# Down matrices by output block behind the last gate/up slabs, and four more modulation slabs on VectorE

## The chip, the cores and the metric

The kernel runs on the 8 NeuronCores of one Trainium2 chip. Every core runs the same program on its own tokens: cores 0 and 4 take the two latent sequences, the other six share the sixteen prompts. No core talks to another. The metric is the device time in microseconds (us) of the slowest core; before the change its median over 3 runs is 1312.68 us (1311.31 to 1312.77).

## What is computed

Two trunk layers. Each is a SwiGLU feed-forward block (FFN), a mixer, and a second FFN; so there are four FFNs, called FFN 0 to FFN 3 here (`fi` in the code). Layer 0's mixer is attention beside a recurrent unit, layer 1's is a two-dimensional DFT.

```python
def swiglu(h, w_gate, w_up, w_down):
    return (jax.nn.silu(h @ w_gate) * (h @ w_up)) @ w_down
...
        mod = (s_cond @ prm['w_ada'][l] + prm['b_ada'][l]).reshape(-1, N_MOD, D_MODEL)
        hh = modulate(rms_norm(x, g[0]), mod[:, 0], mod[:, 1])
        x = x + 0.5 * mod[:, 2][:, None, :] * swiglu(hh, prm['ffn1_gate'][l], prm['ffn1_up'][l], prm['ffn1_down'][l])
```

The model width is 1024, the hidden width of an FFN 2816 (22 blocks of 128), and a core has 1024 tokens, worked in two halves `t` of 512. The modulation `mod` is a vector-matrix product with a 1024 x 9216 matrix in each layer; it is cut into 18 slabs of 512 columns, named (layer, slab), as (0, 8).

## The kernel before

Weights lie in HBM as float32 and become bfloat16 on the way in, in DMAs that GpSimd (POOL) issues. A ring of four slots (`RING`) takes slabs of 1024 KB (the size after the cast): 11 gate/up slabs for each FFN (two hidden blocks, gate and up), the modulation slabs, and the mixers' weights. `WD` holds one FFN's whole down matrix, 5632 KB, loaded in 11 chunks of 512 KB, two hidden blocks each.

An FFN has two stages. In the **gate/up stage** TensorE (PE) works through 44 pairs, numbered 0 to 43: a pair is one hidden block for one token half, 8 matmuls of gate and 8 of up (`mm8`, L376 to L381). ScalarE takes the silu, VectorE multiplies it with the up product into `HID` (`hidden`). From pair 16 (FFN 0) or 8 (FFNs 1 to 3) on, a gate/up slab serves four consecutive pairs: slab 6 is first needed by pair 24, slab 7 by pair 28, slab 8 by 32, slab 9 by 36, slab 10 by 40. In the **down stage** 16 output blocks (two halves `t` of eight blocks `d`) of 22 matmuls each follow (L454), and VectorE adds each to `X`.

A modulation slab is turned into 512 numbers in one of two ways. `ada` (PE, L383 to L392) does 32 matmuls of one column on the slab itself. `ada_add` (VectorE) multiplies its eight chunks with the condition and sums them, two chunks after each of four pairs, and `ada_sum` (PE, L394 to L401) then does 8 one-column matmuls. `ADA_GU` gives the pair at which such a sum begins in the gate/up stage, `ADA_DN` the output block in the down stage; in FFN 0's down stage the slabs go through `ada`, in the later ones through `ada_add`.

What orders the loads is one list. `pool_program` goes through it in order, and each load first waits until the slab that held its slot is given up (`given_up`): a gate/up slab after the last pair that reads it, a summed modulation slab after VectorE's eighth chunk. The slot is chosen at build time as the one given up first. GpSimd waits in order, so a load that waits holds back all that stand behind it.

```python
ADA_DN = {0: {0: (0, 8), 2: (0, 9), 4: (0, 6), 6: (0, 7)},
...
            e.dma_start(out=WD[:, 2 * i:2 * i + 2, :], in_=wdn_d[fi][:, 2 * i:2 * i + 2, :]).then_inc(s_wd, 16)
...
            q.wait_ge(s_wd, 16 * NG * (fi + 1))
```

Before, the down chunks stand behind gate/up slabs 3 to 7 (FFN 0) and 1 to 9 (the others) in `ffn` of the POOL program, and PE waits for all of them once, ahead of the down stage. In FFN 2 the first chunk waits until FFN 1's down stage has ended (`s_dn` 32), in FFN 3 until the DFT has (`s_fm` 26).

Of the kernel before, what the change touches and what calls it, by code (L numbers as in the profile page):

```python
# [8 lines left out]
BF16 = mybir.dt.bfloat16  # L9
# [24 lines left out]
for _n in LEAD:  # L34
# [4 lines left out]


ADA_PRO = [(0, 2), (0, 3), (0, 0), (0, 1)]
ADA_GU = {0: {14: (0, 4), 20: (0, 5)},
          1: {10: (0, 16), 15: (0, 17), 20: (1, 2), 25: (1, 3), 30: (1, 0), 35: (1, 1)},
          2: {8: (1, 8), 16: (1, 9), 24: (1, 6), 32: (1, 7), 36: (1, 10)},
          3: {8: (1, 16), 16: (1, 17)}}
ADA_DN = {0: {0: (0, 8), 2: (0, 9), 4: (0, 6), 6: (0, 7)},
          1: {0: (1, 4), 3: (1, 5)},
          2: {0: (1, 11), 3: (1, 14)},
          3: {}}
# [4 lines left out]
for _fi in range(4):  # L54
    ADA_ORDER += [ADA_GU[_fi][p] for p in sorted(ADA_GU[_fi])]
    ADA_ORDER += [ADA_DN[_fi][p] for p in sorted(ADA_DN[_fi])]
    if _fi == 0:
        ADA_ORDER += ADA_MIX
    if _fi == 2:
# [109 lines left out]
def build():  # L169
# [3 lines left out]
    def din(name, shape, dt=F32):  # L173
        return nc.dram_tensor(name, list(shape), dt, kind="ExternalInput").ap()
# [4 lines left out]
    xin = din("xin", [2, 128, 8, 512])  # L179
    par_d = din("par", [128, NPAR])  # L180
    wgu_d = din("wgu", [4, NG, 128, 16, 256])
    wdn_d = din("wdn", [4, 128, NF, D])
    wada_d = din("wada", [2, 18, 128, 8, 512])
    win_d = din("win", [5, 128, 8, 512])
    wout_d = din("wout", [2, 2, 128, 8, 512])
# [13 lines left out]
    def sb(name, shape, dt):  # L199
        return es.enter_context(nc.sbuf_tensor(name, list(shape), dt))  # L200
# [1 line left out]
    X = sb("X", [128, 2, 8, 512], F32)  # L202
    H = sb("H", [128, 8, T], BF16)
    HID = sb("HID", [128, NF, T], BF16)
    WD = sb("WD", [128, NF, D], BF16)
    RING = sb("RING", [128, SLOTS, 16, 256], BF16)
    SCR = sb("SCR", [128, 30 * 512], BF16)
    ONESB = sb("ONESB", [128, 128], BF16)
# [11 lines left out]
    PS = [PP[i // 2][:, (i % 2) * 512:(i % 2) * 512 + 512] for i in range(8)]  # L220
# [10 lines left out]

    scr = SCR[:]
    hid = HID[:].rearrange("p f t -> p (f t)")
    wdr = WD[:].rearrange("p f t -> p (f t)")


    SQ = view(scr, 0, [8, 512], BF16)
# [42 lines left out]
    def sem(name):  # L280
        return es.enter_context(nc.semaphore(name))

    def tk(t):
        return slice(t * 512, (t + 1) * 512)
# [28 lines left out]
    def wm(jj, j):  # L313
# [3 lines left out]
    s_par, s_sb2, s_cs, s_ft, s_bd = sem("par_in"), sem("sbias_in"), sem("cs1_in"), sem("dft_in"), sem("bd_in")  # L317
    s_x = [sem("x_in0"), sem("x_in1")]
    s_ring = [sem(f"ring_in{i}") for i in range(SLOTS)]
    s_wd = sem("wd_in")  # L320
    s_ctx = sem("ctx_in")

    s_dsu, s_asu, s_one = sem("dve_setup"), sem("act_setup"), sem("v_ones")
# [4 lines left out]
    s_gm, s_um, s_sg, s_hid, s_dn, s_xup = (sem("gate_mm"), sem("up_mm"), sem("silu"), sem("hid"),  # L328
                                            sem("down_mm"), sem("x_ffn"))
# [40 lines left out]
    def pe_program(e):  # L370
        q = Eng(e)
# [48 lines left out]
        def ffn(fi):  # L420
            l, sub = fi // 2, (fi % 2) * 2
            b1 = NORM[l, sub] + 1
            for p, (f, t) in enumerate(PAIRS[fi]):
                pair = fi * NP + p
                filled(("f", fi, f // 2))
                w = RING[:, SLOT["f", fi, f // 2]]
                cols = slice((f % 2) * 128, (f % 2) * 128 + 128)
                pg = (pair % 2) * 2
                q.wait_ge(s_sg, pair - 1)
                mm8(PS[pg], w[:, 0:8], cols, t, s_gm, 8 * (b1 - 1 + t))  # L430
                if p == 0 and fi in (1, 3):
                    for c in range(6, 8):
                        ss(b1, c)
                q.wait_ge(s_hid, pair - 1)
                mm8(PS[pg + 1], w[:, 8:16], cols, t, s_um)
                if p == 4 and fi == 0:
                    for c in range(8):
                        ss(b1, c)
                if p == 0 and fi == 2:
                    ss_added(b1)  # L440
                if p - 6 in ADA_GU[fi]:
                    q.wait_ge(s_rs, 2 * b1 + 1)
                    ada_sum(*ADA_GU[fi][p - 6])
            q.wait_ge(s_wd, 16 * NG * (fi + 1))
            nb = NORM[(0, 1) if fi == 0 else (1, 0) if fi == 1 else (1, 1)] if fi < 3 else None
            for t in range(2):
                for d in range(8):
                    g = fi * 16 + t * 8 + d
                    q.wait_ge(s_xup, g - 1)
                    if fi == 1 and g < 18:  # L450
                        q.wait_ge(s_ox, 16)
                    for f in range(NF):
                        q.wait_ge(s_hid, fi * NP + POS[fi][f, t] + 1)
                        ins = e.matmul(PS[4 + g % 2], WD[:, f, d * 128:(d + 1) * 128], HID[:, f, tk(t)],  # L454
                                       start=f == 0, stop=f == NF - 1)
                    ins.then_inc(s_dn, 1)
                    if fi < 3:
                        if t == 0 and fi == 0 and d in ADA_DN[fi]:
                            ada(*ADA_DN[fi][d])
                        if t == 0 and fi > 0 and d - 4 in ADA_DN[fi]:  # L460
                            ada_sum(*ADA_DN[fi][d - 4])
                        if d == 0 and t == 1:
                            ss_added(nb)
# [1023 lines left out]
    def pool_program(e):  # L1487
        q = Eng(e)
# [14 lines left out]
                src, dst = wout_d[use[1], use[2]], slab(use)  # L1503
            e.dma_start(out=dst, in_=src).then_inc(s_ring[s], 16)  # L1504

        def load_down(fi, i):

            if fi == 1:
                q.wait_ge(s_yb, 4)
            elif fi == 2:  # L1510
                q.wait_ge(s_dn, 32)
            elif fi == 3:
                q.wait_ge(s_fm, 26)
            e.dma_start(out=WD[:, 2 * i:2 * i + 2, :], in_=wdn_d[fi][:, 2 * i:2 * i + 2, :]).then_inc(s_wd, 16)  # L1514

        def ffn(fi):
            for use in ffn_uses(fi):
                load(use)
                if fi == 0 and use[0] == "f" and 3 <= use[2] < 8:
                    for i in ((0, 1, 2, 3), (4, 5), (6, 7), (8, 9), (10,))[use[2] - 3]:  # L1520
                        load_down(fi, i)
                    if use[2] == 7:
                        e.dma_start(out=BD[:], in_=bd_d).then_inc(s_bd, 16)
                if fi > 0 and use[0] == "f" and 1 <= use[2] < 10:
                    for i in ((0,), (1,), (2,), (3,), (4,), (5,), (6,), (7, 8), (9, 10))[use[2] - 1]:
                        load_down(fi, i)

        for use in ada_uses(ADA_PRO):
            load(use)
# [200 lines left out]
def make_in_maps(inputs, cores):  # L1730
    f = lambda a: np.asarray(a, dtype=np.float32)
    ca = np.ascontiguousarray
# [9 lines left out]
    shared = {"cs1": consts["cs1"]}  # L1742
    wgu = []
    for l in range(2):
        for k in ("ffn1", "ffn2"):
            g, u = tiled(f(inputs[k + "_gate"])[l], 256), tiled(f(inputs[k + "_up"])[l], 256)
            wgu.append(np.concatenate([g, u], axis=2))
    shared["wgu"] = ca(np.stack(wgu))
    shared["wdn"] = ca(np.stack([f(inputs[k + "_down"])[l].reshape(NF, 128, D).transpose(1, 0, 2)
                                 for l in range(2) for k in ("ffn1", "ffn2")]))  # L1750
    shared["wada"] = ca(np.stack([tiled(f(inputs["w_ada"])[l], 512) for l in range(2)]))
    w = f(inputs["w_in"])[0]
# [87 lines left out]
```

## Time and profile before

| what | us |
|---|---|
| median of 3 runs | 1312.68 |
| the profiled execution, slowest core (core 5) | 1310.1 |
| the other cores of it | 1302.9 to 1309.8 |
| PE busy, of the span | 1209.4 (92%) |
| VectorE (DVE) busy | 557.4 (43%) |
| ScalarE (ACT) busy | 422.4 (32%) |
| GpSimd (POOL) busy | 118.4 (9%) |

The span runs from the first to the last instruction of the core; the runs' median lies 2.6 us above it. All times "at" in this text are us from the span's start. An idle time in square brackets stands ahead of the row's instruction, with what ended it. A DMA's time to landing counts from its issue to the arrival of its last byte's semaphore, the wait in the queue included. KB of a DMA are those that land (bfloat16); it reads twice as many.

### The profile page before, as it was taken

Reading aid. Unit: us, or ns where it says so; the run is one execution under the profiler, and the core shown is the slowest. Engines: PE = TensorE matmul, PEld = TensorE weight load, DVE = VectorE, ACT = ScalarE, POOL = GpSimd, SP = SyncE. Lnnn points to the kernel's source line nnn. Section 1 sums busy time; section 2 is a strip of 40 time slices with the busy share of each in tenths; the row PEclk is TensorE's granted clock in tenths of the full one; section 3 lists DMA queues with packets and bytes.
Section 4 is the critical chain, followed back from the end, with each engine's and each line's share of the span. In section 5 each row is a group of like instructions: output and inputs, shape, how many; then the busy total and the mean of one; then the engine's idle time right before and its main releaser. Section 6 shows DMA issues by size and latency. Waiting matters only on the chain.

```text
span 1310.1 us, 17497 instructions; the slowest of 8 cores (1302.9 to 1310.1 us)
## 1 busy us (share of the span) xinstructions
PE 1209.4 (92%) x6414; PEld 562.1 (43%) x6414; DVE 557.4 (43%) x840; ACT 422.4 (32%) x602; POOL 118.4 (9%) x170
## 2 busy tenths in 40 slices
PE   1599999998796789999899999999997999999999
PEld 0244444443343344444344444444444544444444
DVE  1133321345986655355536443445644353422111
ACT  3351111237777775411111341111134254111100
POOL 1001000011342010001100000100000000010000
PEclk9999999999899889999999999999997999999999
DMA  9979965405436178599991059998316335993011
GB/s 177 200 118 159 168 116 101 93 10 99 99 59 108 37 122 145 92 140 151 171 156 34 1 97 153 149 171 152 68 33 168 58 64 90 158 152 68 17 57 57
DMA packets 27938, 139.75 MB, mean 107 GB/s; under 512 B 5072, under 2 KB 5328, under 8 KB 15952
## 3 DMA queue, kind: packets, MB, share of 16 engines
q0 software_dynamic: 22096, 121.12, 56.1%
q1 hardware_dynamic: 5760, 17.52, 4.0%
q8 instruction: 53, 0.87, 0.3%
q14 instruction: 29, 0.24, 0.1%
HBM read 251.33 MB, written 8.40 MB: 198 GB/s over the span
## 4 chain that ended last, share of the span: by engine, by line
PE 81%; DMA 9%; ACT 5%; DVE 3%; issue 2%; POOL 0%; ACTq 0%; DVEq 0%; POOLq 0%
PE pp L380 43%; PE pp L454 23%; DMA RING<-wgu 6%; PE pp L483 4%; DMA RING<-wada 2%; PE pp L745 2%; ACT SCR L808 2%; PE pp L633 1%; PE pp L616 1%; PE pp L507 1%; PE pp L619 1%; PE pp L553 1%; PE pp L532 1%; ACT H L808 1%; PE pp L390 1%
## 5 line engine op out<-in xcount | busy, mean ns | idle before, releaser
L380 PE MATMUL pp<-H,RING 128*128 128x512 bf16 x2880 | 632.7, 381 | 17.9 <-DMA RING<-wgu 11.8
L380 PEld LDWEIGHTS pp<-H,RING 128*128 128x128 bf16 x2880 | 281.5, 98 | 359.8 <-issue 29.9
L808 ACT ACTIVATE SCR<-pp 128x512 f32<-128x512 f32 (+2 forms) x230 | 154.6, 674 | 515.6 <-PE pp L380 472.4
L454 PE MATMUL pp<-HID,WD 128*128 128x512 bf16 x1408 | 306.3, 379 | 0.0
L1045 DVE TENSOR_TENSOR HID<-SCR,pp 128x512 bf16<-128x512 f32 x176 | 121.0, 688 | 362.8 <-PE pp L380 357.3
L454 PEld LDWEIGHTS pp<-HID,WD 128*128 128x128 bf16 x1408 | 137.1, 98 | 164.3
L1048 DVE SCALAR_TENSOR_TENSOR X<-pp,COEF,X 128x512 f32<-128x512 f32 x96 | 71.9, 751 | 215.6 <-PE pp L454 191.5
L808 ACT ACTIVATE SCR<-X 128x512 bf16<-128x512 f32 (+1 forms) x96 | 58.9, 627 | 220.6 <-DVE X L1048 187.1
L1048 DVE SCALAR_TENSOR_TENSOR SCR<-RING,SCF,SCR 128x512 f32<-128x512 bf16 x133 | 99.6, 749 | 8.7 <-DVE SCR L1048 0.5
L808 ACT ACTIVATE H<-SCR,MOD,COEF 128x512 bf16<-128x512 f32 x96 | 71.8, 805 | 21.4 <-DVE MOD L1045 15.0
L1045 DVE TENSOR_TENSOR SCR<-X,SCR 128x512 f32<-128x512 f32 x96 | 62.2, 686 | 20.9 <-ACT SCR L808 19.3
L1504 POOL DMA_DIRECT2D RING<-wgu x44 | 23.5, 534 | 394.1 <-PE pp L380 255.0
L390 PE MATMUL pp<-SC,RING 128*128 128x1 bf16 x544 | 16.4, 164 | 37.5 <-DMA RING<-wada 34.0
L1504 POOL DMA_DIRECT2D RING<-wada x36 | 19.7, 550 | 315.9 <-PE pp L380 225.6
L1045 DVE TENSOR_TENSOR SCR<-SCR 128x512 f32<-128x512 f32 (+1 forms) x61 | 41.9, 687 | 4.8 <-ACT SCR L808 2.5
L616 PE MATMUL pp<-RING,SB 128*128 128x256 bf16 x160 | 27.7, 302 | 17.5 <-DVE HID L1330 10.8
L483 PE MATMUL pp<-H,RING 128*128 128x512 bf16 x160 | 39.4, 379 | 0.0
L633 PE MATMUL pp<-SCR,HID 128*128 128x256 bf16 x224 | 36.9, 292 | 0.0
L1514 POOL DMA_DIRECT2D WD<-wdn x44 | 23.5, 538 | 114.7 <-PE pp L454 76.1
L390 PEld LDWEIGHTS pp<-SC,RING 128*128 128x128 bf16 x544 | 16.1, 99 | 40.6 <-issue 39.0
L619 PE MATMUL pp<-HID 64*128 64x256 bf16 x224 | 23.9, 297 | 9.4 <-ACT SCR L808 9.4
L808 ACT ACT_TABLE_LOAD x22 | 28.2, 1283 | 12.0 <-DMA PAR<-par 4.0
(108 smaller groups left out, 658.6 us busy)
## 6 DMA issues: line engine op xcount, KB each, us to landing
RING<-wgu POOLq DMA_DIRECT2D x44, 1024.0 KB, 14.9
RING<-wada POOLq DMA_DIRECT2D x36, 1024.0 KB, 11.8
WD<-wdn POOLq DMA_DIRECT2D x44, 512.0 KB, 17.5
RING<-win POOLq DMA_DIRECT2D x5, 1024.0 KB, 9.0
X<-xin SPq DMA_DIRECT2D x2, 2048.0 KB, 17.0
RING<-wout POOLq DMA_DIRECT2D x4, 1024.0 KB, 10.7
yout<-X SPq DMA_DIRECT2D x16, 256.0 KB, 2.0
RING<-btab POOLq DMA_DIRECT2D x4, 896.0 KB, 8.2
```

The source lines that it names most:

```text
L380: ins = e.matmul(out, wv[:, k, cols], H[:, k, tk(t)], start=k == 0, stop=k == 7)
L390: ins = e.matmul(PS[ADA_PS.get((l, s), 7)][:, cc:cc + 1], w[:, k, cc * 128:(cc + 1) * 128], SC[:, k:k + 1], start=k == 0, stop=k == 7)
L454: ins = e.matmul(PS[4 + g % 2], WD[:, f, d * 128:(d + 1) * 128], HID[:, f, tk(t)], start=f == 0, stop=f == NF - 1)
L483: ins = e.matmul(PS[OUT_PS[o]], w[:, k, (d % 4) * 128:(d % 4) * 128 + 128], mixed_rows(l, k, t), start=k == 0, stop=k == 7)
L616: e.matmul(S[:, h, a, :], SB2[:, own, :], tb[:, h, var, i0 * 64:(i0 + 4) * 64], start=a == 0, stop=False)
L619: ins = e.matmul(S[:, h, a, :], keys(j, h, jt), Qb[h * 64:h * 64 + 64, j % 2, c * 256:(c + 1) * 256], start=a == 0 and not local, stop=a == 1)
L633: ins = e.matmul(PS[4 + ci % 2][:, h * 256:(h + 1) * 256], Vz[:, jt, j, h * 64:h * 64 + 128], EB[n % 3][:, h, a, :], start=first and a == ...
L745: ins = e.matmul(PP[i % 2][:, tk(part)], AB[:, tt, g, part * 128:(part + 1) * 128], tab[:, tt, tk(tb)], start=tt == 0, stop=tt == 7)
L808: return e.activation(out=out, in_=in_, func=func, **kw)
L1045: return e.tensor_tensor(out=out, in0=in0, in1=in1, op=op)
L1048: return e.scalar_tensor_tensor(out=out, in0=in0, scalar=scalar, in1=in1, op0=op0, op1=op1)
L1504: e.dma_start(out=dst, in_=src).then_inc(s_ring[s], 16)
```

## The change

It does three things. The down matrix is laid out by output block `d` (in HBM, in `WD`, and in the matmul's operand), and is loaded in 8 blocks of 704 KB with a semaphore each; output block `d` waits for its own block alone. The blocks are issued two each behind gate/up slabs 7, 8, 9 and 10, in all four FFNs. And modulation slabs (0, 8), (0, 9), (0, 6) and (0, 7) leave FFN 0's down stage: they join (0, 4) and (0, 5) as sums over chunks on VectorE in FFN 0's gate/up stage, which now begin at pairs 13, 18, 23, 28, 33 and 37.

```diff
--- before.py
+++ after.py
@@ -39,11 +39,11 @@
 
 
 ADA_PRO = [(0, 2), (0, 3), (0, 0), (0, 1)]
-ADA_GU = {0: {14: (0, 4), 20: (0, 5)},
+ADA_GU = {0: {13: (0, 4), 18: (0, 5), 23: (0, 8), 28: (0, 9), 33: (0, 6), 37: (0, 7)},
           1: {10: (0, 16), 15: (0, 17), 20: (1, 2), 25: (1, 3), 30: (1, 0), 35: (1, 1)},
           2: {8: (1, 8), 16: (1, 9), 24: (1, 6), 32: (1, 7), 36: (1, 10)},
           3: {8: (1, 16), 16: (1, 17)}}
-ADA_DN = {0: {0: (0, 8), 2: (0, 9), 4: (0, 6), 6: (0, 7)},
+ADA_DN = {0: {},
           1: {0: (1, 4), 3: (1, 5)},
           2: {0: (1, 11), 3: (1, 14)},
           3: {}}
@@ -179,7 +179,7 @@
     xin = din("xin", [2, 128, 8, 512])
     par_d = din("par", [128, NPAR])
     wgu_d = din("wgu", [4, NG, 128, 16, 256])
-    wdn_d = din("wdn", [4, 128, NF, D])
+    wdn_d = din("wdn", [4, 8, 128, NF, 128])
     wada_d = din("wada", [2, 18, 128, 8, 512])
     win_d = din("win", [5, 128, 8, 512])
     wout_d = din("wout", [2, 2, 128, 8, 512])
@@ -202,7 +202,7 @@
     X = sb("X", [128, 2, 8, 512], F32)
     H = sb("H", [128, 8, T], BF16)
     HID = sb("HID", [128, NF, T], BF16)
-    WD = sb("WD", [128, NF, D], BF16)
+    WD = sb("WD", [128, 8, NF, 128], BF16)
     RING = sb("RING", [128, SLOTS, 16, 256], BF16)
     SCR = sb("SCR", [128, 30 * 512], BF16)
     ONESB = sb("ONESB", [128, 128], BF16)
@@ -231,7 +231,7 @@
 
     scr = SCR[:]
     hid = HID[:].rearrange("p f t -> p (f t)")
-    wdr = WD[:].rearrange("p f t -> p (f t)")
+    wdr = WD[:].rearrange("p d f n -> p (d f n)")
 
 
     SQ = view(scr, 0, [8, 512], BF16)
@@ -317,7 +317,7 @@
     s_par, s_sb2, s_cs, s_ft, s_bd = sem("par_in"), sem("sbias_in"), sem("cs1_in"), sem("dft_in"), sem("bd_in")
     s_x = [sem("x_in0"), sem("x_in1")]
     s_ring = [sem(f"ring_in{i}") for i in range(SLOTS)]
-    s_wd = sem("wd_in")
+    s_wd = [sem(f"wd_in{d}") for d in range(8)]
     s_ctx = sem("ctx_in")
 
     s_dsu, s_asu, s_one = sem("dve_setup"), sem("act_setup"), sem("v_ones")
@@ -441,17 +441,17 @@
                 if p - 6 in ADA_GU[fi]:
                     q.wait_ge(s_rs, 2 * b1 + 1)
                     ada_sum(*ADA_GU[fi][p - 6])
-            q.wait_ge(s_wd, 16 * NG * (fi + 1))
             nb = NORM[(0, 1) if fi == 0 else (1, 0) if fi == 1 else (1, 1)] if fi < 3 else None
             for t in range(2):
                 for d in range(8):
                     g = fi * 16 + t * 8 + d
                     q.wait_ge(s_xup, g - 1)
+                    q.wait_ge(s_wd[d], 16 * (fi + 1))
                     if fi == 1 and g < 18:
                         q.wait_ge(s_ox, 16)
                     for f in range(NF):
                         q.wait_ge(s_hid, fi * NP + POS[fi][f, t] + 1)
-                        ins = e.matmul(PS[4 + g % 2], WD[:, f, d * 128:(d + 1) * 128], HID[:, f, tk(t)],
+                        ins = e.matmul(PS[4 + g % 2], WD[:, d, f, :], HID[:, f, tk(t)],
                                        start=f == 0, stop=f == NF - 1)
                     ins.then_inc(s_dn, 1)
                     if fi < 3:
@@ -1503,27 +1503,24 @@
                 src, dst = wout_d[use[1], use[2]], slab(use)
             e.dma_start(out=dst, in_=src).then_inc(s_ring[s], 16)
 
-        def load_down(fi, i):
+        def load_down(fi, d):
 
             if fi == 1:
                 q.wait_ge(s_yb, 4)
             elif fi == 2:
-                q.wait_ge(s_dn, 32)
+                q.wait_ge(s_dn, 25 + d)
             elif fi == 3:
                 q.wait_ge(s_fm, 26)
-            e.dma_start(out=WD[:, 2 * i:2 * i + 2, :], in_=wdn_d[fi][:, 2 * i:2 * i + 2, :]).then_inc(s_wd, 16)
+            e.dma_start(out=WD[:, d], in_=wdn_d[fi, d]).then_inc(s_wd[d], 16)
 
         def ffn(fi):
             for use in ffn_uses(fi):
                 load(use)
-                if fi == 0 and use[0] == "f" and 3 <= use[2] < 8:
-                    for i in ((0, 1, 2, 3), (4, 5), (6, 7), (8, 9), (10,))[use[2] - 3]:
-                        load_down(fi, i)
-                    if use[2] == 7:
+                if use[0] == "f" and use[2] >= 7:
+                    for d in range(2 * (use[2] - 7), 2 * (use[2] - 7) + 2):
+                        load_down(fi, d)
+                    if fi == 0 and use[2] == 10:
                         e.dma_start(out=BD[:], in_=bd_d).then_inc(s_bd, 16)
-                if fi > 0 and use[0] == "f" and 1 <= use[2] < 10:
-                    for i in ((0,), (1,), (2,), (3,), (4,), (5,), (6,), (7, 8), (9, 10))[use[2] - 1]:
-                        load_down(fi, i)
 
         for use in ada_uses(ADA_PRO):
             load(use)
@@ -1746,7 +1743,7 @@
             g, u = tiled(f(inputs[k + "_gate"])[l], 256), tiled(f(inputs[k + "_up"])[l], 256)
             wgu.append(np.concatenate([g, u], axis=2))
     shared["wgu"] = ca(np.stack(wgu))
-    shared["wdn"] = ca(np.stack([f(inputs[k + "_down"])[l].reshape(NF, 128, D).transpose(1, 0, 2)
+    shared["wdn"] = ca(np.stack([f(inputs[k + "_down"])[l].reshape(NF, 128, 8, 128).transpose(2, 1, 0, 3)
                                  for l in range(2) for k in ("ffn1", "ffn2")]))
     shared["wada"] = ca(np.stack([tiled(f(inputs["w_ada"])[l], 512) for l in range(2)]))
     w = f(inputs["w_in"])[0]
```

On GpSimd, in FFN 0's gate/up stage, from gate/up slab 6 to the end of the stage. `RING<-wgu` is a gate/up slab, `RING<-wada` a modulation slab, `WD<-wdn` a part of the down matrix; `up_mm` is PE's count of pairs, `ada_sum` VectorE's count of chunks. Before, slabs 6 to 10 and the four modulation slabs of the down stage:

```order
L1504 DMA RING<-wgu 128x4096 [waits ada_sum]
L1514 DMA WD<-wdn 128x2048 x2
L1504 DMA RING<-wgu 128x4096 [waits up_mm]
L1514 DMA WD<-wdn 128x2048
L1523 DMA BD<-bd 128x2048
L1504 DMA RING<-wgu 128x4096 [waits up_mm]
L1504 DMA RING<-wgu 128x4096 [waits ada_sum]
L1504 DMA RING<-wgu 128x4096 [waits up_mm]
L1504 DMA RING<-wada 128x4096 [waits up_mm] x4
```

The same stretch with the change: slab 6, slab 7, and from there two blocks and a modulation slab between each two gate/up slabs.

```order
L1504 DMA RING<-wgu 128x4096 [waits up_mm]
L1504 DMA RING<-wgu 128x4096 [waits ada_sum]
L1514 DMA WD<-wdn 128x2816 x2
L1504 DMA RING<-wada 128x4096 [waits up_mm]
L1504 DMA RING<-wgu 128x4096 [waits up_mm]
L1514 DMA WD<-wdn 128x2816 x2
L1504 DMA RING<-wada 128x4096 [waits ada_sum]
L1504 DMA RING<-wgu 128x4096 [waits up_mm]
L1514 DMA WD<-wdn 128x2816 x2
L1504 DMA RING<-wada 128x4096 [waits ada_sum]
L1504 DMA RING<-wgu 128x4096 [waits up_mm]
L1514 DMA WD<-wdn 128x2816 x2
```

Between slab 7 and slab 10 there now stand six blocks and three modulation slabs, where there stood one chunk and the small matrix `BD`; and slab 7 waits for a sum on VectorE, where it waited for a pair.

On PE, FFN 0's down stage (L454) with the modulation (L390) between its blocks. Before:

```order
L454 MATMUL pp<-HID,WD 128x512 x22
L390 MATMUL pp<-SC,RING 128x1 x32
L454 MATMUL pp<-HID,WD 128x512 x44
L390 MATMUL pp<-SC,RING 128x1 x32
L454 MATMUL pp<-HID,WD 128x512 x44
L390 MATMUL pp<-SC,RING 128x1 x32
```

With the change the four groups of 32 are gone (L418 is a norm's sum; L507 belongs to the mixer):

```order
L400 MATMUL pp<-ONESB,SCR 128x1
L454 MATMUL pp<-HID,WD 128x512 x198
L418 MATMUL pp<-SCR,ONESB 128x512
L454 MATMUL pp<-HID,WD 128x512 x154
L507 MATMUL pp<-H,RING 128x512 x16
```

In their place there are four more groups of 8 (L399, L400) in the gate/up stage.

On GpSimd, FFN 2 from slab 7 to slab 10 with the change:

```order
L1504 DMA RING<-wgu 128x4096 [waits ada_sum]
L1514 DMA WD<-wdn 128x2816 [waits down_mm] x2
L1504 DMA RING<-wgu 128x4096 [waits up_mm]
L1514 DMA WD<-wdn 128x2816 [waits down_mm] x2
L1504 DMA RING<-wada 128x4096 [waits up_mm]
L1504 DMA RING<-wgu 128x4096 [waits ada_sum]
L1514 DMA WD<-wdn 128x2816 [waits down_mm] x2
L1504 DMA RING<-wada 128x4096 [waits up_mm]
L1504 DMA RING<-wgu 128x4096 [waits up_mm]
L1514 DMA WD<-wdn 128x2816 [waits down_mm] x2
```

Before, five chunks (2560 KB) stood between slab 7 and slab 10 of this FFN; now six blocks do (4224 KB), and two more behind slab 10. The two modulation slabs stood there before. FFN 1 has two in this stretch too, (1, 0) ahead of slab 8 and (1, 1) ahead of slab 9; FFN 3 has none.

## Rows read from the trace of the kernel before

**Rows 1.** The page's head, and the DMA engines' busy tenths in 40 slices.

```profile
span 1310.1 us, 17497 instructions; the slowest of 8 cores (1302.9 to 1310.1 us)
DMA  9979965405436178599991059998316335993011
```

**Rows 2.** The page's chain that ended last, by line.

```profile
PE pp L380 43%; PE pp L454 23%; DMA RING<-wgu 6%; PE pp L483 4%; DMA RING<-wada 2%; PE pp L745 2%; ACT SCR L808 2%; PE pp L633 1%; PE pp L616 1%; PE pp L507 1%; PE pp L619 1%; PE pp L553 1%; PE pp L532 1%; ACT H L808 1%; PE pp L390 1%
```

**Rows 3.** Waits of PE, whole span: us in total, times, longest.

```profile
PE pp L380 <- DMA RING<-wgu: 11.8, 5, 4.6
```

**Rows 4.** Timeline of PE in FFN 0: start, us, what, [idle before].

```profile
138.35 12.13 PE L380 MATMUL pp<-H,RING 128*128 128x512 bf16 x48 [2.45 <-DMA RING<-wgu]
...
150.53 58.87 PE L380 MATMUL pp<-H,RING 128*128 128x512 bf16 x272
209.23 4.91 PE L454 MATMUL pp<-HID,WD 128*128 128x512 bf16 x22
213.98 0.94 PE L390 MATMUL pp<-SC,RING 128*128 128x1 bf16 x32
214.78 9.66 PE L454 MATMUL pp<-HID,WD 128*128 128x512 bf16 x44
```

**Rows 5.** Stretches: busy us of PE, PEld, DVE, ACT, POOL; PEclk, DMA share, GB/s.

```profile
100.00:120.00 20.00, 20.00 (x94) 9.01 (x93) 10.18 (x16) 3.18 (x6) 3.71 (x7) 1.00 1.01 154
...
140.00:160.00 20.00, 20.00 (x97) 9.01 (x96) 4.71 (x9) 3.52 (x6) 1.06 (x2) 0.96 1.03 168
```

**Rows 6.** Stretch just behind FFN 1's last wait for a slab, same columns.

```profile
653.60:660.50 6.90, 4.71 (x12) 1.72 (x13) 0.00 (x0) 0.60 (x1) 0.00 (x0) 0.51 1.04 172
```

**Rows 7.** Timeline of POOL in FFN 0: slabs 6 and 7 are issued.

```profile
117.84 0.53 POOL L1504 DMA_DIRECT2D RING<-wgu  x1 [8.69 <-DVE SCR L1048]
...
122.44 0.54 POOL L1504 DMA_DIRECT2D RING<-wgu  x1 [3.01 <-PE pp L380]
```

**Rows 8.** The page's DMA issues: KB each, median us to landing.

```profile
WD<-wdn POOLq DMA_DIRECT2D x44, 512.0 KB, 17.5
RING<-win POOLq DMA_DIRECT2D x5, 1024.0 KB, 9.0
```

**Rows 9.** Timeline of DVE in FFN 0: products, then two chunks of a sum.

```profile
108.19 0.69 DVE L1045 TENSOR_TENSOR HID<-SCR,pp 128x512 bf16<-128x512 f32 x1 [1.50 <-PE pp L380]
108.79 1.60 DVE L1048 SCALAR_TENSOR_TENSOR SCR<-RING,SCF,SCR 128x512 f32<-128x512 bf16 x2
```

**Rows 10.** Timeline of PE in FFN 1: pairs 28, 32, 36 and the down stage.

```profile
622.06 13.97 PE L380 MATMUL pp<-H,RING 128*128 128x512 bf16 x64 [0.50 <-DMA RING<-wgu]
637.21 13.97 PE L380 MATMUL pp<-H,RING 128*128 128x512 bf16 x64 [1.00 <-DMA RING<-wgu]
655.79 5.92 PE L380 MATMUL pp<-H,RING 128*128 128x512 bf16 x16 [4.60 <-DMA RING<-wgu]
...
686.11 23.91 PE L454 MATMUL pp<-HID,WD 128*128 128x512 bf16 x110
```

**Rows 11.** Timeline of POOL in FFN 1: slab 7 is issued.

```profile
608.09 0.53 POOL L1504 DMA_DIRECT2D RING<-wgu  x1 [12.25 <-PE pp L380]
```

**Rows 12.** Timeline of PE in FFN 2: pairs 31 to 38, and the down stage.

```profile
870.84 27.79 PE L380 MATMUL pp<-H,RING 128*128 128x512 bf16 x128
...
916.13 23.91 PE L454 MATMUL pp<-HID,WD 128*128 128x512 bf16 x110
```

**Rows 13.** POOL's slab 7 in FFN 2, by its tile in a window of its own.

```profile
L1504 POOL DMA_DIRECT2D RING<-wgu x1: 528/528/528, 835.5 to 835.5; - x1
...
DMA to landing us min/median/max: 15.0/15.0/15.0
```

**Rows 14.** The same of slab 7 in FFN 3, issued to an empty queue.

```profile
L1504 POOL DMA_DIRECT2D RING<-wgu x1: 528/528/528, 1148.4 to 1148.4; - x1
...
DMA to landing us min/median/max: 9.7/9.7/9.7
```

**Rows 15.** Timeline of PE: FFN 3's down stage begins.

```profile
1230.74 76.14 PE L454 MATMUL pp<-HID,WD 128*128 128x512 bf16 x352
```

## The prediction

> **What bounds the kernel now.** I read the page's head and its chain of waits first. PE's own matmuls make up most of the chain, the gate/up matmuls (L380) 43% and the down matmuls (L454) 23%; the largest thing on it that is no computation is the gate/up slabs' DMA, 6% [rows 2]. The page's row of DMA shows these engines at 9 tenths in long stretches [rows 1]. So the question is which transfers PE waits for. The list of PE's waits answers it: after the start, 11.8 us in 5 waits for slabs [rows 3]. Then I read the timeline of PE around them, and beside it that of POOL, which issues the loads in one fixed order.
>
> Three things in those rows carry the argument. A pair takes 58.70 / 17 = 3.45 us at full clock (from 150.53 to 209.23, 272 matmuls [rows 4]). The DMA queue serves in the order of issue and at a fixed pace by bytes: in FFN 1, slab 7 is there at 622.06 less some 0.24 us, slab 8 at 637.21, slab 9 at 655.79, with 2560 KB and 3072 KB moved in between [rows 10], which is 6.06 and 6.19 us for 1024 KB; the 168 GB/s of a full stretch is 6.24 [rows 5]. I take 6.2 us for a slab, gate/up or modulation, and 4.26 us for a 704 KB block. And a wait of 2 to 5 us costs more than itself: after the 4.60 us wait 16 matmuls took 5.92 us instead of 3.45 [rows 10], in a stretch whose granted clock was 0.51, the lower level of 1.2 GHz [rows 6]; after the 2.45 us wait 48 took 12.13 instead of 10.36 [rows 4]. I count 2.5 us after a long wait and 1.8 after a short one.
>
> **FFN 0.** Slab 7 now takes the slot of modulation slab (0, 5), whose sum begins at pair 18. Before, the sum begun at pair 14 gave its slot up for a load issued at 117.84 [rows 7]. Four pairs later is 131.65, against 122.44 for slab 7 before [rows 7]. The queue is empty then, so it lands 9.7 us later, as slab 7 of FFN 3 did [rows 14], at 141.35. From here every load that follows is issued before the one ahead of it is through: each is released by a pair some 14 us after the last, and the queue has over 20 us of work for that time. So the landings are a sum: two blocks (8.5), slab (0, 9) (6.2) and slab 8 (6.2) end at 162.25; two blocks, (0, 6) and slab 9 at 183.15; two blocks, (0, 7) and slab 10 at 204.05.
>
> PE needs them as follows. Slab 6 loses the wait of 2.45 us, since three chunks that stood ahead of it are gone and it goes out with the release at 122.44; pair 24 begins at 138.35 - 2.45 = 135.9. Pair 32 is due at 163.9 (with 0.2 us for each sum on PE), so slab 8 is in time. Pair 36 is due at 177.9 and waits 5.5 us for slab 9, to 183.4. Pair 40 would follow at 199.9 (13.8 for four pairs, 0.2, 2.5 of clock) and waits 4.4 us, to 204.3. The stage ends at 204.3 + 13.8 + 0.2 + 2.5 = 220.8, against 209.23 [rows 4]: **+11.6**. VectorE waits about 5 us each for (0, 6) and (0, 7), which hides behind the same waits of PE. The sums themselves are free: two chunks take 1.60 us, and VectorE idles 1.50 us even in a pair that has them [rows 9]; that cover is gone only where a slab is late.
>
> The down stage gets back the four groups of 32 matmuls, 0.8 us each (from 213.98 to 214.78 [rows 4]; 4 x 0.78): **-3.1**. Blocks 6 and 7 land at 212.6, long before PE needs them, and the wait for each block costs nothing there.
>
> **FFN 1.** Slab 7 goes out at 608.09 as before [rows 11], now to an empty queue, and lands at 617.8. Blocks, (1, 0) and slab 8: 638.7; blocks, (1, 1) and slab 9: 659.6; blocks and slab 10: 674.3. Pair 32 is due at 635.7 (637.21 less the waits of 0.50 and 1.00 [rows 10], which end), and waits 3.2 us. Pair 36 is due at 654.7, clock included, and waits to 659.8, where it began at 655.79 [rows 10]. From there it is as before, a wait and a slow start, and slab 10 is in time at 676.3: **+4.0**.
>
> **FFN 2.** It had no wait. POOL no longer stands still until FFN 1's down stage has ended, so slab 2 and a modulation slab come earlier, but PE waited for neither: nothing. Slab 7 lands at 850.5 as before [rows 13]. Six blocks, (1, 7), (1, 10) and slabs 8 to 10 are 25.6 + 31.0 us: slab 10 lands at 907.1. Pair 40 is due four pairs before 916.13 [rows 12], at 902.3; it waits 5.0 us, part of it a pair early, through VectorE, for whom (1, 10) comes at 900.9. The row of eight pairs at 870.84 [rows 12] shows the stage running without a gap until there. End at 907.3 + 13.8 + 2.0 = 923.1 against 916.13: **+7.0**.
>
> **FFN 3.** Without modulation slabs in the stretch slab 10 lands at 1158.1 + 6 x 4.26 + 3 x 6.2 = 1202.3 [rows 14], and pair 40 is due at 1216.9, four pairs before 1230.74 [rows 15]: 0.
>
> Matmuls and weight loads read the same number of bytes from either layout; 32 DMAs instead of 44 spare POOL some issues, which nobody waits for. The sum is 11.6 - 3.1 + 4.0 + 7.0 = **+19.5 us** on a span of 1310.1, which makes 1329.6. The median of the runs stands 2.6 us above that execution, so 1312.7 + 19.5 = **1332.2**.
>
> **Bounds.** What the trace doesn't show is the pace with 704 KB blocks, the first landing, and the clock after each wait. Best: 6.06 us for 1024 KB [rows 10], 9.0 us for a load into an empty queue [rows 8], and no clock lost, as after the wait of 1.00 us [rows 10]; then FFN 0 comes to +3.9, FFN 1 to +0.2, FFN 2 to +3.8, in all +7.9, 1320.6. Worst: 154 instead of 168 GB/s over the first 20 us of each chain, as at 100 us [rows 5] (+1.7 each, 5.1), and half of the 6.9 us at low clock [rows 6] after each wait (+3.2): 1340.5. I stay near the middle, since blocks and slabs have the same form of rows.
>
> The queue's pace is also where the Trainium skill speaks. A slab's 6.2 us are 2 MB read from HBM, 338 GB/s. HBM Reference, in Specifications, gives a core about 358 GB/s when both cores of a pair stream, which would be an estimated 5.86 us for a slab; by that pace, with the rest as above, the sum would be about +11 and the time 1323.5. No full stretch here runs that fast, so I stay with the rows.
>
> **The rivals.** (1) *Slabs pass the blocks.* If the queue let a slab by that is issued after two blocks, every wait for slabs from FFN 0's pair 24 on would go: 2.45 + 1.8 in FFN 0, 0.5 + 1.0 + 4.6 + 2.5 in FFN 1, and 3.1 in the down stage, 1296.8. It decides once slab 10 of FFN 0 is there by 192, which needs 5.0 us for 1024 KB where 6.2 is seen. For it: the chunks moved away are just those that stand ahead of slabs that are late now. Against: in FFN 1 the step from slab 7 to slab 8 is 15.15 us, just what a chunk, a modulation slab and the slab itself take [rows 10]. I give it 0.08.
>
> (2) *A block costs by its rows, not by its bytes.* A block has 128 rows like a 512 KB chunk [rows 8]; at a chunk's 3.1 us the chains shorten by 7.0 us in FFNs 0 and 2 and by 4.6 at slab 9 of FFN 1. Then FFN 0 ends near +1 with the down stage, FFNs 1 and 2 near 0: about 1313. Against it, chunks and slabs have equal numbers of rows and the same price by bytes (6.06 and 6.19 above). 0.05.
>
> (3) *The change does not do what it says*: POOL's order shows that it does; the late slabs follow from that very order, so I give it nothing.
>
> **How the numbers follow.** A measurement here can tell 0.2%, 2.6 us, from no change. The late slabs, with all their bounds, lie above 1315: slower, 0.87. Rival 2 is "same", 0.05; rival 1 is faster, 0.08. The range holds the bounds, 1320.6 to 1340.5, and a few us on each side for bounds that miss together: 1316 to 1343; rivals 1 and 2 and the tails, some 2 in 10, stay out.
>
> **What would show it.** Right: in FFN 0, PE waits near pairs 36 and 40 (some 10 us in all) and none at pair 24, and the down stage begins near 221; in FFN 1 the waits remain, at 32 and 36; in FFN 2 a new one of about 5 us near pair 40; none in FFN 3; PE's waits for slabs near 26 us instead of 11.8; VectorE waits for modulation slabs. FFN 0's down stage is 3.1 us shorter. Wrong: no wait for slabs after pair 24 of FFN 0, or slabs that land ahead of blocks issued before them, or a step of under 5 us for 1024 KB.

## The result, and the profile after

The change makes the kernel slower: 1337.23 us (1336.48 to 1338.95 over 4 runs) against 1312.68 (3 runs), a ratio of 1.0192 with an interval of 1.0179 to 1.0205. The forecast was 1332.2 in a range of 1316 to 1343. Some executions of a version run longer, with one half of the chip (cores 0 to 3 or 4 to 7) at a lower granted clock; they are left out, and of e4_chunks below, whose trace is of such an execution, only cores of the other half are read. To compare with the experiments below, every version's ratio to the kernel before is taken times 1312.7; that puts the change at 1337.9.

The page's head of the kernel after, the PE and DMA tenths and its chain by line:

```profile
span 1334.6 us, 17412 instructions; the slowest of 8 cores (1324.7 to 1334.6 us)
...
DMA  9938999106334377467996106699814414679011
...
PE pp L380 42%; PE pp L454 23%; DMA RING<-wgu 9%; PE pp L483 3%; DMA RING<-wada 2%; PE pp L745 2%; ACT SCR L808 2%; PE pp L633 1%; PE pp L616 1%; PE pp L619 1%; PE pp L507 1%; PE pp L553 1%; PE pp L532 1%; ACT H L808 1%; ACT HID L808 1%
```

The slabs' DMA has grown from 6 to 9% of the chain [rows 2]. The waits of PE after the change (us in total, times, longest):

```profile
PE pp L380 <- DMA RING<-wgu: 29.1, 7, 7.3
...
PE pp L380 <- DVE HID L1045: 3.7, 1, 3.7
```

Where there were 11.8 us in 5 waits for slabs [rows 3], there are now 29.1 in 7, and one of 3.7 us for VectorE that is new. VectorE in turn waits for modulation slabs, 28.6 us in 6 waits where it was 5.6 in one before:

```profile
DVE SCR L1052 <- DMA RING<-wada: 28.6, 6, 8.5
```

FFN 0's gate/up stage on PE, from pair 32 on (start, us, what, [idle before]):

```profile
163.89 10.52 PE L380 MATMUL pp<-H,RING 128*128 128x512 bf16 x48 [1.16 <-DMA RING<-wgu]
174.46 3.61 PE L380 MATMUL pp<-H,RING 128*128 128x512 bf16 x16
184.59 15.99 PE L380 MATMUL pp<-H,RING 128*128 128x512 bf16 x64 [6.53 <-DMA RING<-wgu]
205.66 15.66 PE L380 MATMUL pp<-H,RING 128*128 128x512 bf16 x64 [4.89 <-DMA RING<-wgu]
221.36 42.89 PE L454 MATMUL pp<-HID,WD 128*128 128x512 bf16 x198
```

Three waits, for slabs 8, 9 and 10. Each of the two long ones is followed by 64 matmuls in 15.99 and 15.66 us, where such a row is 13.97 at full clock [rows 10]; the stretch behind the first shows the lower level of 1.2 GHz for part of the time, a granted clock of 0.66 in the mean over 7 us (columns as in rows 5):

```profile
184.00:191.00 7.00, 6.41 (x21) 2.55 (x22) 0.67 (x3) 0.60 (x1) 0.00 (x0) 0.66 1.04 177
```

The down stage that follows has no modulation in it: 198 matmuls run on without a break, and it takes 297.54 - 221.36 = 76.2 us up to the mixer's first matmul, where before it took 79.4 (209.23 [rows 4] to 288.62).

FFN 1 and FFN 2 on PE. In FFN 1 the waits are at pairs 32 and 36; in FFN 2 one inside pair 39, for VectorE, and one at pair 40:

```profile
652.87 15.67 PE L380 MATMUL pp<-H,RING 128*128 128x512 bf16 x64 [7.33 <-DMA RING<-wgu]
673.57 5.20 PE L380 MATMUL pp<-H,RING 128*128 128x512 bf16 x16 [5.03 <-DMA RING<-wgu]
...
703.18 23.91 PE L454 MATMUL pp<-HID,WD 128*128 128x512 bf16 x110
...
779.77 3.62 PE L380 MATMUL pp<-H,RING 128*128 128x512 bf16 x16
...
921.30 2.36 PE L380 MATMUL pp<-H,RING 128*128 128x512 bf16 x8 [3.68 <-DVE HID L1045]
924.92 12.72 PE L380 MATMUL pp<-H,RING 128*128 128x512 bf16 x48 [1.27 <-DMA RING<-wgu]
...
941.13 21.10 PE L454 MATMUL pp<-HID,WD 128*128 128x512 bf16 x97
```

Stage by stage, the slowest core of before (5) against that of after (6); FFN 1's first gate/up matmul is at 522.78 before and at 532.77 after, FFN 2's at 762.70 and 779.77, FFN 3's at 1077.07 and 1101.57:

| stage | before | after | difference | forecast |
|---|---|---|---|---|
| start to the end of FFN 0's gate/up stage | 209.23 | 221.36 | +12.1 | +11.6 |
| from there to FFN 1's first pair | 313.55 | 311.41 | -2.1 | -3.1 |
| FFN 1, gate/up | 163.33 | 170.41 | +7.1 | +4.0 |
| FFN 1, down | 76.59 | 76.59 | 0 | 0 |
| FFN 2, gate/up | 153.43 | 161.36 | +7.9 | +7.0 |
| FFN 2's down stage and mixer | 160.94 | 160.44 | -0.5 | 0 |
| FFN 3, gate/up | 153.67 | 153.67 | 0 | 0 |

The differences add to the 24.5 us by which the spans differ, 1334.6 against 1310.1. In the second row the down stage gained 3.2, as forecast; the rest of it, up to FFN 1's first pair, is 235.2 us against 234.2. Four of the versions below (e1_spread, e2_oldmod, e3_last, e5_one) have 234.9 to 236.8 there, so this 1 us does not go with the blocks' places.

### The profile page after: what moved, and what is told of

It is laid out like the page before. It is cut to its first block, busy times and chain, and to the rows that moved or that the text cites. A ratio compares the mean times of both kernels' runs of the same rounds, so it can differ in the third digit from the quotient of the medians.

```text
span 1334.6 us, 17412 instructions; the slowest of 8 cores (1324.7 to 1334.6 us)
## 1 busy us (share of the span) xinstructions
PE 1215.5 (91%) x6318; PEld 561.2 (42%) x6318; DVE 583.0 (44%) x880; ACT 422.3 (32%) x602; POOL 113.6 (9%) x158
## 4 chain that ended last, share of the span: by engine, by line
PE 79%; DMA 11%; ACT 4%; DVE 3%; issue 2%; POOL 0%; DVEq 0%; ACTq 0%; POOLq 0%
PE pp L380 42%; PE pp L454 23%; DMA RING<-wgu 9%; PE pp L483 3%; DMA RING<-wada 2%; PE pp L745 2%; ACT SCR L808 2%; PE pp L633 1%; PE pp L616 1%; PE pp L619 1%; PE pp L507 1%; PE pp L553 1%; PE pp L532 1%; ACT H L808 1%; ACT HID L808 1%
## 5 line engine op out<-in xcount | busy, mean ns | idle before, releaser
L380 PE MATMUL pp<-H,RING 128*128 128x512 bf16 x2880 | 639.4, 384 | 39.4 <-DMA RING<-wgu 29.1
L454 PE MATMUL pp<-HID,WD 128*128 128x512 bf16 x1408 | 305.7, 379 | 0.0
L454 PEld LDWEIGHTS pp<-HID,WD 128*128 128x128 bf16 x1408 | 137.3, 98 | 165.0
L1048 DVE SCALAR_TENSOR_TENSOR SCR<-RING,SCF,SCR 128x512 f32<-128x512 bf16 x161 | 120.6, 749 | 10.0
L1045 DVE TENSOR_TENSOR SCR<-SCR 128x512 f32<-128x512 f32 (+1 forms) x65 | 44.6, 686 | 4.9 <-ACT SCR L808 2.5
L390 PE MATMUL pp<-SC,RING 128*128 128x1 bf16 x416 | 12.5, 164 | 36.0 <-DMA RING<-wada 32.4
L483 PE MATMUL pp<-H,RING 128*128 128x512 bf16 x160 | 39.4, 379 | 0.0
L553 PE MATMUL pp<-H,RING 128*128 128x512 bf16 x128 | 32.0, 389 | 0.1
L390 PEld LDWEIGHTS pp<-SC,RING 128*128 128x128 bf16 x416 | 12.2, 99 | 38.2 <-issue 37.5
## 6 DMA issues: line engine op xcount, KB each, us to landing
RING<-win POOLq DMA_DIRECT2D x5, 1024.0 KB, 20.9
```

The source lines that it names most:

```text
L380: ins = e.matmul(out, wv[:, k, cols], H[:, k, tk(t)], start=k == 0, stop=k == 7)
L454: ins = e.matmul(PS[4 + g % 2], WD[:, d, f, :], HID[:, f, tk(t)], start=f == 0, stop=f == NF - 1)
L483: ins = e.matmul(PS[OUT_PS[o]], w[:, k, (d % 4) * 128:(d % 4) * 128 + 128], mixed_rows(l, k, t), start=k == 0, stop=k == 7)
L553: ins = e.matmul(PS[QK_PP[u] * 2 + half], w[:, k, c0:c0 + 128], H[:, k, tk(t)], start=k == 0, stop=k == 7)
L1045: return e.tensor_tensor(out=out, in0=in0, in1=in1, op=op)
L1048: return e.scalar_tensor_tensor(out=out, in0=in0, scalar=scalar, in1=in1, op0=op0, op1=op1)
```

## The experiments

Three theories were held against each other. **Q**: the loads stand in one queue that serves in order and at a price by bytes; slabs 8 to 10 are late because two blocks each were put ahead of them, in FFN 0 with four more modulation slabs. **L**: the layout by output block, or PE's eight waits instead of one, cost time. **M**: the four more sums are the loss, through VectorE and the slots of the ring.

**Blocks early and spread** (e1_spread). The layout, the semaphores and the six sums as in the change:

```diff
...
-                if use[0] == "f" and use[2] >= 7:
-                    for d in range(2 * (use[2] - 7), 2 * (use[2] - 7) + 2):
+                if use[0] == "f":
+                    for d in ({3: (0, 1, 2), 4: (3, 4), 5: (5,), 6: (6,), 7: (7,)}.get(use[2], ()) if fi == 0
+                              else (use[2] - 1,) if 1 <= use[2] <= 8 else ()):
```

> The blocks of 704 KB keep their layout and their own semaphores, and the six modulation sums stay, but the blocks go out early and spread: behind gate/up slabs 3 to 7 in FFN 0 (three, two, one, one, one) and one each behind slabs 1 to 8 in the others. Theory Q (the queue: slabs 8 to 10 are late because two blocks each stand ahead of them): FFN 1 and FFN 2 fall back to where they were before the change, FFN 2 without any wait; FFN 0 keeps waits of some 6 us near pairs 20 and 24, since its queue has four more slabs than before. In all 1315 us (1311 to 1319). Theory L (the layout by output block, or the eight waits of PE, cost time by themselves): stays over 1328. Theory M (the four more sums, through VectorE and the ring's slots, are the loss, not the blocks): FFN 0 keeps all its 15 us, FFN 1 and 2 keep theirs too, over 1328.

Measured: ratio 1.0013 (1.0002 to 1.0024), 1314.4 us. Two waits of FFN 0 and FFN 1 on PE:

```profile
128.44 15.79 PE L380 MATMUL pp<-H,RING 128*128 128x512 bf16 x63 [5.77 <-DMA RING<-wgu]
...
642.57 13.97 PE L380 MATMUL pp<-H,RING 128*128 128x512 bf16 x62 [2.20 <-DMA RING<-wgu]
659.58 3.61 PE L380 MATMUL pp<-H,RING 128*128 128x512 bf16 x16 [3.04 <-DMA RING<-wgu]
```

FFN 0's wait is 5.77 us and lies early, at pair 20; FFN 1 has short ones as before [rows 10], and FFN 2 none. With the layout, the eight waits and the sums in place, 23 of the 25 us are gone: L is out, and M as an account of FFNs 1 and 2. The stages say the same of L: FFN 1's down stage takes 76.59 us in both layouts (table above).

**The modulation slabs back in the down stage** (e2_oldmod). Blocks stay behind slabs 7 to 10:

```diff
-ADA_GU = {0: {13: (0, 4), 18: (0, 5), 23: (0, 8), 28: (0, 9), 33: (0, 6), 37: (0, 7)},
+ADA_GU = {0: {14: (0, 4), 20: (0, 5)},
...
-ADA_DN = {0: {},
+ADA_DN = {0: {0: (0, 8), 2: (0, 9), 4: (0, 6), 6: (0, 7)},
```

> The blocks stay behind slabs 7 to 10, but the modulation slabs (0, 8), (0, 9), (0, 6) and (0, 7) go back to FFN 0's down stage and to TensorE. Theory Q: FFN 0's queue has room, so its gate/up stage has no wait after pair 4 and ends near 205; FFNs 1 and 2 keep their waits; the down stage is 3.1 us longer again. In all 1321 us (1317 to 1325). Theory M: all of the loss goes, 1313 or less. Theory L: FFN 0 stays as it is, over 1330.

Measured: ratio 1.0088 (1.0072 to 1.0103), 1324.3 us. FFN 0's down stage begins at 205.18, with nothing late after pair 4, and FFN 1 keeps two waits:

```profile
205.18 4.91 PE L454 MATMUL pp<-HID,WD 128*128 128x512 bf16 x22
...
638.00 16.60 PE L380 MATMUL pp<-H,RING 128*128 128x512 bf16 x64 [5.56 <-DMA RING<-wgu]
658.43 6.26 PE L380 MATMUL pp<-H,RING 128*128 128x512 bf16 x16 [3.84 <-DMA RING<-wgu]
```

So in FFN 0 neither part does the harm alone: the blocks at their new places fit while the queue has two modulation slabs, and no longer when it has six; six slabs without blocks ahead fit too, as the next version shows. In FFNs 1 and 2, whose sums the change does not touch, the blocks alone do it.

**All blocks behind slab 10** (e3_last):

```diff
+            late = 0
...
-                if use[0] == "f" and use[2] >= 7:
-                    for d in range(2 * (use[2] - 7), 2 * (use[2] - 7) + 2):
-                        load_down(fi, d)
+                if use == ("f", fi, 10) or late:
+                    n = 2 if late < 4 and ADA_DN[fi] else 8 - late
+                    for d in range(late, late + n):
+                        load_down(fi, d)
+                    late += n
...
```

> All eight blocks go out behind slab 10, in FFNs 1 and 2 with the two modulation slabs of the down stage between them (two blocks, a slab, two blocks, a slab, four blocks); layout, semaphores and sums as in the change. Theory Q: no block stands ahead of any slab, so no slab is late in FFNs 0 to 3 after pair 4; slab 10 of FFN 0 lands near 188, the last block near 222, and output block d needs its own only at 206 + 4.75 d, so the down stage does not wait either. In all 1299 us (1295 to 1303). Theory L: the layout's own cost stays, over 1325. Theory M: FFN 0's 15 us stay, near 1315.

Measured: ratio 0.9901 (0.9886 to 0.9916), 1299.7 us: faster than both kernels, and 1.0% faster than the one before. Its waits of PE, columns as above:

```profile
PE pp L380 <- DMA RING<-wgu: 2.8, 1, 2.8
...
PE pp L454 <- DMA WD<-wdn: 0.3, 1, 0.3
```

The beginnings of the down stages of FFNs 0 and 1 in its timeline of PE:

```profile
206.17 1.02 PE L454 MATMUL pp<-HID,WD 128*128 128x512 bf16 x4
...
671.72 23.91 PE L454 MATMUL pp<-HID,WD 128*128 128x512 bf16 x110
```

And in FFN 0 the issue and landing of slab 10 and of the last two blocks, each by its tile on POOL:

```profile
L1504 POOL DMA_DIRECT2D RING<-wgu x1: 528/528/528, 178.8 to 178.8; - x1
DMA to landing us min/median/max: 9.6/9.6/9.6
...
L1514 POOL DMA_DIRECT2D WD<-wdn x2: 591/594/598, 182.5 to 183.0; - x2
DMA to landing us min/median/max: 36.7/38.3/39.8
```

Only the early wait for slab 2 is left. All six sums are in place, so M is out for FFN 0 as well. Slab 10 lands at 178.8 + 9.6 = 188.4, the last block at 183.0 + 39.8 = 222.8, where Q said 188 and 222; the down stage has begun at 206.17 and is only at its fourth block by then. PE waits for a block once in the whole run, 0.3 us. With one wait for the whole matrix FFN 0's down stage could not have begun before 222.8; so it is the semaphore for each block that makes this place possible (argued from the landings, not tried). Most of what this version gains on the kernel before is in FFN 1, whose gate/up stage takes 154.5 us (517.25 to 671.72) instead of 163.3: the old waits for slabs 7 to 9 are gone there too.

**Old chunks at the change's places** (e4_chunks). The chunk layout and the one semaphore of before, with the sums of the change:

```diff
-                    for d in range(2 * (use[2] - 7), 2 * (use[2] - 7) + 2):
-                        load_down(fi, d)
+                    for i in ((0, 1, 2), (3, 4, 5), (6, 7), (8, 9, 10))[use[2] - 7]:
+                        load_down(fi, i)
```

> The layout of before (11 chunks of 512 KB, one semaphore, PE waits for all of them ahead of the down stage) at the change's places: three chunks behind slab 7, three behind slab 8, two behind slab 9, three behind slab 10; the six sums stay. Between slab 7 and slab 10 that is 4096 KB instead of 4224. Theory Q, with a price by bytes: slabs 8 to 10 are as late as in the change, 1337 us (1333 to 1341). Theory L: layout and waits are gone, so it falls below 1331. If a block is dearer than its bytes, the chunks move slab 10 forward and it comes out at 1326 to 1332.

Measured: ratio 1.0161 (1.0141 to 1.0182), 1333.9 us, inside Q's band at its lower end. By bytes Q wanted about the change's time: 0.8 us less in FFNs 0 and 2, whose slab 10 has 128 KB less ahead of it, and 1.5 more in FFN 1, whose slab 9 has 256 KB more. It came out 4.0 below the change, where the interval of this ratio alone is 2.7 us to either side. So with the layout and the one wait of before, 21 of the 25 us are still lost at these places.

**One chunk more ahead of slab 10** (e6_chunks9). As the last, with `((0, 1), (2, 3, 4), (5, 6, 7, 8), (9, 10))`.

> The old chunks of 512 KB again, with the one semaphore, now two behind slab 7, three behind slab 8, four behind slab 9 and two behind slab 10: 9 chunks, 4608 KB, ahead of slab 10, where the change has 4224 KB and the chunk version before had 4096. Theory Q, with a price by bytes: slab 10 comes 2.3 us later than in the change in FFNs 0, 1 and 2, slabs 8 and 9 a little earlier; 1341 us (1337 to 1346), so slower than the change, though the layout and the eight waits are those of before. Theory L: below 1331.

Measured: ratio 1.0251 (1.0233 to 1.0269), 1345.7 us, the slowest of all, again without the new layout. Its waits for slabs 9 and 10 in FFN 0, and one for slab 10 in FFN 1 that the change does not have:

```profile
187.39 15.80 PE L380 MATMUL pp<-H,RING 128*128 128x512 bf16 x64 [7.81 <-DMA RING<-wgu]
...
212.86 16.71 PE L380 MATMUL pp<-H,RING 128*128 128x512 bf16 x64 [9.49 <-DMA RING<-wgu]
...
698.68 8.75 PE L380 MATMUL pp<-H,RING 128*128 128x512 bf16 x32 [3.72 <-DMA RING<-wgu]
```

The value lies at the upper end of its band, and between the two chunk versions are 11.8 us where the bytes alone account for some 6 (3.1 us for a chunk, in FFNs 0 and 2). The stages of core 6 in both traces (spans 1332.1 and 1346.5) say where the rest is. FFN 0's gate/up stage is 8.0 us longer, FFN 1's 2.5 and FFN 2's 4.0. In FFN 1 the wait for slab 10 shown above is new. In FFN 0 slab 7 lands 1.7 us later (145.4 against 143.7), the step from there to slab 10 takes 67.2 us for 10752 KB against 61.8 for 10240 KB, and the longer wait costs 1 us more of slow matmuls. So the sign and the order hold, but the price for 1024 KB is 6.4 us in one chain and 6.2 in the other.

**One block each behind slabs 7 to 9, five behind slab 10** (e5_one):

```diff
-                    for d in range(2 * (use[2] - 7), 2 * (use[2] - 7) + 2):
+                    for d in (range(use[2] - 7, use[2] - 6) if use[2] < 10 else range(3, 8)):
```

> As the change, but one block stands behind each of slabs 7, 8 and 9 and five behind slab 10. Theory Q: the landings of slabs 8, 9 and 10 move forward by one, two and three blocks of 4.24 us (the mean of the six between slabs 7 and 10 in FFN 0 of the change's trace). In FFN 0 slab 9 is in time and slab 10 comes near 193, about 1 us late; in FFN 1 slab 8 stays some 3 us late and slab 9 some 1 us; FFN 2 has no wait. In all 1304 us (1300 to 1308), between the version with all blocks behind slab 10 (1298) and the change (1337). If the place of the blocks decided as a whole and not their number ahead of a slab, it would be either of these two.

Measured: ratio 0.9991 (0.9980 to 1.0003), 1311.5 us: between the two versions, as Q says of the sign, but 7 us above its value and outside its band, a miss. FFN 0's waits on PE and its down stage:

```profile
181.27 13.97 PE L380 MATMUL pp<-H,RING 128*128 128x512 bf16 x63 [1.81 <-DMA RING<-wgu]
198.22 15.45 PE L380 MATMUL pp<-H,RING 128*128 128x512 bf16 x62 [2.80 <-DMA RING<-wgu]
213.71 26.49 PE L454 MATMUL pp<-HID,WD 128*128 128x512 bf16 x120
```

The issue and landing of slab 7 and of slab 10:

```profile
L1504 POOL DMA_DIRECT2D RING<-wgu x1: 531/531/531, 133.4 to 133.4; - x1
DMA to landing us min/median/max: 9.8/9.8/9.8
...
L1504 POOL DMA_DIRECT2D RING<-wgu x1: 531/531/531, 180.0 to 180.0; - x1
DMA to landing us min/median/max: 18.0/18.0/18.0
```

And the stretch between, columns as in rows 5:

```profile
143.00:198.00 55.00, 50.32 (x251) 23.06 (x253) 31.97 (x52) 8.91 (x15) 8.14 (x15) 1.00 1.02 160
```

From slab 7 (133.4 + 9.8 = 143.2) to slab 10 (198.0) the queue moves three blocks and six slabs, 8256 KB, in 54.8 us: 6.8 us for 1024 KB, at a DMA share of 1.02. In the change's FFN 0 the same step is 10368 KB in 63.1 us (142.3 to 205.4), 6.2. Q's price of 6.2 thus does not hold in every backlog. In FFN 1 slab 8 was in time, where 3 us were expected, and slab 9 kept PE waiting 3.37 us, where 1 was.

## Why the prediction was right, and which terms were off

**The mechanism.** FFNs 0, 1 and 2 lose time at the pairs that were named, with one more in FFN 0, and for the reason that was given; FFN 3 loses nothing; the down stage of FFN 0 gains 3.2 us where 3.1 were forecast. The experiments show the cause from both sides: blocks taken from ahead of slabs 8 to 10 give all of it back and more (e3_last), with three of the six there it is 11.8 us more than with none (e5_one), and chunks of the old layout in their place bring it again (e4_chunks, e6_chunks9). The forecast sum was 19.5 us and the spans differ by 24.5: 3.1 of the 5.0 that were missing are FFN 1's, 0.9 FFN 2's, 0.5 FFN 0's, and 0.5 are left from the rows behind FFN 0 and FFN 2.

**FFN 0**: slabs 9 and 10 were forecast to start pairs 36 and 40 at 183.4 and 204.3, and did so at 184.59 and 205.66; the end at 220.8, measured 221.36. One step missed in it: slab 8 was forecast to be in time and kept PE waiting 1.16 us. The first landing was too short here as well, slab 7 took 11.7 us instead of 9.7; but it went out at 130.65 instead of 131.65, and the slow matmuls behind the two long waits cost 2.0 and 1.7 us (15.99 and 15.66 against 13.97) where 2.5 each were counted. That the end agrees to 0.6 us is thus in part luck.

**FFN 1** is the term that was too small, 4.0 for 7.1. Counted from the stage's first pair, slab 8 was due to be used 116.1 us in (638.9 - 522.78) and was used 120.1 us in (652.87 - 532.77); the step from slab 8 to slab 9 was then 20.7 us, where 20.9 were forecast. So all of it lies ahead of slab 8: in the landing of slab 7 and in the first loads behind it. The stretch of the change that begins with slab 7 in FFN 1, and the one after it:

```profile
618.00:638.00 20.00, 20.00 (x101) 9.21 (x100) 11.67 (x19) 3.58 (x6) 3.87 (x8) 1.00 0.94 148
638.00:658.00 20.00, 12.67 (x59) 5.47 (x57) 5.92 (x11) 1.79 (x3) 1.99 (x4) 0.83 1.03 169
```

The first 20 us ran at 148 GB/s, then 169. The row for it was there before, 154 GB/s at 100 us [rows 5], and stood in the forecast as its worst bound only; it should have been in the sum. Slab 7 took 11.3 us to land in FFN 1 where 9.7 had been taken from FFN 3 [rows 14]; on core 7, which issued it 0.7 us earlier by its own clock, it took 8.4. Cores 6 and 7:

```profile
L1504 POOL DMA_DIRECT2D RING<-wgu x1: 531/531/531, 618.1 to 618.1; - x1
DMA to landing us min/median/max: 11.3/11.3/11.3
...
L1504 POOL DMA_DIRECT2D RING<-wgu x1: 528/528/528, 617.4 to 617.4; - x1
DMA to landing us min/median/max: 8.4/8.4/8.4
```

**FFN 2** came to 7.9 for 7.0, with the wait inside pair 39 for VectorE and the one at pair 40 as said (3.68 and 1.27, 4.95 in all, for 5.0).

**PE's waits for slabs** were to be near 26 us, the one in FFN 2 with its part through VectorE included, and are 29.1 and 3.7, 32.8. Of the difference 4.1 are FFN 1's (7.33 and 5.03 for 3.2 and 5.1) and 2.7 FFN 0's (1.16, 6.53 and 4.89 for 0, 5.5 and 4.4).

**The pace.** From 151 to 205 us the eight cores of the change land 167 to 174 GB/s in stretches of 14 to 20 us and read twice that, 334 to 348. The Trainium skill (HBM Reference, Specifications) has a core's share at about 358 GB/s when both cores of a pair stream, by which the time would have been an estimated 1323.5. The measured time is 1337.2; the measurement decides, and it decides for the rows.

**The rivals.** Slabs do not pass blocks: in FFN 0 of the change the loads land in the order of issue, slab 7 at 142.3, two blocks by 151.0, (0, 9) at 157.7, slab 8 at 163.7, and so on to slab 10 at 205.4, where 192 would have shown the rival. A block does not cost by its rows: the six in that chain take 4.2 us each, where a chunk's price would have been 3.1.

## What to carry to other kernels

In a queue that serves in order, a load's place is a deadline for all that is issued after it: put the load with the latest need last, and all of it: one block each ahead of slabs 8, 9 and 10 still cost 11.8 us against none. The layout by output block is what lets a load come late, since each block is needed some 4.75 us after the one before it; here that slack went unused, as six of the blocks stood ahead of slabs that are needed earlier. Before moving loads, add up the bytes between the release of one slot and the need of the last slab behind it, in each stage: FFN 0 asked for 10368 KB after slab 7, and PE leaves some 51 us for them (in e3_last, which does not wait there, slab 7 lands at 141.0 and pair 40 begins at 192.16).

## What the runs showed of the hardware

After a pause the queue of the slowest core does not reach its pace at once, though its engines count as busy nearly all the time: 138 to 152 GB/s landed in the first 16 to 20 us, then 166 to 172 (FFNs 0, 1 and 2 of the change alike).

```profile
131.00:151.00 20.00, 20.00 (x102) 9.17 (x100) 11.95 (x20) 3.39 (x6) 3.76 (x7) 1.00 0.91 138
151.00:171.00 20.00, 18.84 (x95) 8.43 (x94) 9.75 (x16) 3.18 (x6) 2.69 (x6) 1.00 1.03 169
...
853.00:869.00 16.00, 16.00 (x83) 7.39 (x82) 5.76 (x11) 2.39 (x4) 2.72 (x6) 1.00 0.99 152
869.00:889.00 20.00, 20.00 (x102) 9.16 (x101) 9.77 (x16) 3.58 (x6) 2.13 (x4) 1.00 1.02 166
```

Part of the first stretch is the time until the first bytes move (its DMA share is 0.91 to 0.99), but not all.

The traces of the other cores add something that goes with it. In FFN 0 of the change, in each of the pairs 0 and 1, 2 and 3, 4 and 5, 6 and 7, the core that issues slab 7 first by its own clock has it in 7.7 to 9.2 us, the other in 10.6 to 11.8. And in FFN 3 of the kernel before, where one core of each pair was ahead by 3 to 6 us, that one landed 187 to 195 GB/s over 10 us, more than any core in the long backlogs above, and its neighbour 122 to 153. Cores 4 and 5 there:

```profile
1148.00:1158.00 10.00, 9.95 (x54) 4.65 (x54) 3.43 (x7) 1.79 (x3) 1.10 (x3) 1.00 1.02 193
...
1148.00:1158.00 10.00, 10.00 (x48) 4.47 (x46) 4.53 (x7) 1.79 (x3) 2.63 (x5) 1.00 0.77 122
```

So a long first landing goes with a neighbouring core that is already loading; that the neighbour is its cause is argued, as no run had one core alone. That is not the whole of it: in the version with one block behind each slab all eight cores stayed at 160 to 162 GB/s over 55 us, and why they did was not tried and stays open.
